# A hybrid attention and expert layer: query weights loaded in two transfers of 120 and 8 rows beside the gathers

## The chip, the cores and the metric

The kernel runs on one core of a Trainium2 chip. Its time is the device time of one execution in microseconds, as a median over runs. A core has five engines that take instructions (PE for matrix products, DVE, ACT and POOL for vectors, SP for nothing but transfers here) and 16 DMA engines that move the bytes of every transfer, whichever engine issued it.

## The reference

One layer over 256 tokens of width 2048, all in float32. The first part is a mixer (stick-breaking attention, and compressed, selected and windowed attention). The second part is a feed-forward layer that looks its weights up, and the change concerns it:

```python
def peer_ffn(h, w_query, sub_keys, expert_u, expert_v):   # 8 heads, 16 picks each
    ...
        qc = (xc @ w_query).reshape(C, PEER_HEADS, 2, half)
        s = jnp.einsum('chpd,hpnd->chpn', qc, sub_keys, preferred_element_type=jnp.float32)
        top_s, top_i = lax.top_k(s, PEER_TOPK)
    ...
        best_s, best_pos = lax.top_k(cand_s, PEER_TOPK)
        expert_idx = jnp.take_along_axis(cand_i, best_pos, axis=-1)
        g = jax.nn.softmax(best_s, axis=-1)
        u = expert_u[expert_idx]
        vv = expert_v[expert_idx]
        act = jax.nn.gelu(jnp.einsum('chkd,cd->chk', u, xc, preferred_element_type=jnp.float32))
        return jnp.einsum('chk,chkd->cd', (g * act).astype(vv.dtype), vv)
```

Each token takes 8 x 16 = 128 rows of 2048 numbers (8 KB) from each of two tables of 16384 rows.

## The kernel before

**The stages.** Up to about 470 us the kernel does the mixer: weights stream through four buffers `raw`, are split into two parts (`split_hi`, `split_lo`) and multiplied. Then comes the stage of the gathers, up to the end.

**The gathers.** Tokens lie on the 128 partitions, 256 tokens as two tiles. A pair of tile and head makes a "head", 16 heads with 16 picks each, so 256 picks. For a pick POOL issues one indirect transfer from `expert_u` (line 566) and, 18 picks later, one from `expert_v` (line 571): 512 gathers of 128 rows x 8 KB = 1 MB. They land in a ring of eight buffers (in the tensors `big` and `more_rows`). POOL issues a gather when the buffer's last content has been read (`ring_free`), in a fixed order. DVE multiplies a row of `u` with the token (line 1317). A row of `v` is weighted and added, its first 1024 columns by PE (line 1794) and the others by DVE (line 1335).

**The query weights.** `w_query` is 2048 x 2048, loaded by SP in 32 steps of 512 KB (`load_query`, line 429), each step into one buffer of 128 partitions x 4 KB. Steps 0 to 7 are loaded in the mixer, and steps 8 to 31 from a cycle of twelve buffers: four `raw`, four `spare` (over `split_hi` and `split_lo`), four `ahead` (in `big`). From step 8 on, a partition's 4 KB are two runs of 2 KB. PE uses the steps between the gathers' products (`queries`, line 1770), one every five picks, and a load waits until the step that its buffer held last has been used (`query_used`). Steps 16 to 31 carry the queries of later heads: 16 to 19 go to `ahead`, 20 to 23 to `raw`, 24 to 27 to `spare`, 28 to 31 to `ahead`.

**Semaphores.** Each buffer has its `query_loaded`, which a transfer raises by 16 when all of it has landed. PE waits on it in `query_here`.

**Small loads at the start.** ACT's queue issues the gains and tables, by code of this form, whose sources have 16, 8, 8, 1, 1, 32, 32 and 32 rows (norm2, sb_out, nsa_out, q_norm, k_norm, cmp_pe, the bias table, the one-hot table):

```python
            for src, row, n in ((norm2_g[0], G_NORM2, 16), (sb_out_g[0], G_MIX, 8),
                                (nsa_out_g[0], G_MIX + 8, 8), (q_norm_g[0], G_Q, 1), (k_norm_g[0], G_K, 1)):
                act.dma_start(gain_rows[row:row + n, :], src.rearrange("(a n) -> a n", n=P)).then_inc(sem("gains_loaded"), 16)
```

POOL's queue also loads a bias table in eight transfers (`big<-bias_dram`), each into 16 partitions, 12 KB a partition.

Of the kernel before, what the change touches and what calls it, by code (L numbers as in the profile page):

```python
# [14 lines left out]
P = 128  # L15
# [35 lines left out]
STEPS_PER_CHUNK = D * CHUNK // P // STEP  # L51
# [45 lines left out]
QUERY_FIRST = STEPS_PER_CHUNK  # L97
QUERY_CYCLE = 3 * RAW
QUERY_STEPS = W_CHUNKS * STEPS_PER_CHUNK
QUERY_AT = {12 + 2 * n: n for n in range(QUERY_FIRST)}  # L100
LAST_STEPS = SPLIT
PICKS = HEADS * TOPK
# [52 lines left out]
def layer(nc, x, norm1_g, w_in, cmp_pe, cmp_k_w1, cmp_k_w2, cmp_v_w1, cmp_v_w2, q_norm_g, k_norm_g,  # L155
          rel_bias_table, sb_out_g, nsa_out_g, w_out, norm2_g, peer_w_query, peer_sub_keys,
          peer_expert_u, peer_expert_v, onehot, out):
    with ExitStack() as ctx:
# [8 lines left out]
        def sem(name):  # L167
            if name not in sems:
                sems[name] = ctx.enter_context(nc.semaphore(name))
            return sems[name]  # L170
# [54 lines left out]
        def part(n, at=None):  # L225
# [86 lines left out]
        query_loaded = {n: sem(f"query_loaded_{n}") for n in  # L312
                        [k + str(i) for k in ("ahead", "raw", "spare") for i in range(RAW)] + ["pqt1", "pqt2", "pqt3", "rest0"]}
        query_used = sem("query_used")

        def query_name(n):

            if n < QUERY_FIRST:
                return ("ahead0", "ahead1", "ahead2", "ahead3", "pqt1", "pqt2", "pqt3", "rest0")[n]
            i = (n - QUERY_FIRST) % QUERY_CYCLE  # L320
            return ("raw", "spare", "ahead")[i // RAW] + str(i % RAW)

        def query_place(n):
            k, i = query_name(n)[:-1], int(query_name(n)[-1])
            if k == "pqt":
                return PQT[:, 4 * i:4 * i + 4, :].rearrange("p w n -> p (w n)")
            if k == "rest":
                return ring_rest
            return {"ahead": ahead, "raw": raw, "spare": spare}[k][:, i, :]

        def query_here(eng, n):

            eng.wait_ge(query_loaded[query_name(n)], 16 * sum(query_name(m) == query_name(n) for m in range(n + 1)))

        def row_here(eng, g):

# [44 lines left out]
        def _(sp):  # L381
            def load(slot, src, shape=None):
                dst = raw[:, slot, :]
                if shape:
                    dst = dst[:, 0:shape[0] * shape[1]].rearrange("p (a b) -> p a b", a=shape[0])
                sp.dma_start(dst, src).then_inc(raw_loaded[slot], 16)
# [35 lines left out]
            def load_query(n):  # L422
                c, q = divmod(n, STEPS_PER_CHUNK)
                if c:
                    src, a = wq_k[:, 2 * q:2 * q + 2, c * CHUNK:(c + 1) * CHUNK], 2
                else:
                    h, q = divmod(q, HEAD_STEPS)
                    src, a = wq_k[:, HEAD_K * q:HEAD_K * (q + 1), h * 2 * HD:(h + 1) * 2 * HD], HEAD_K
                sp.dma_start(query_place(n).rearrange("p (a b) -> p a b", a=a), src).then_inc(query_loaded[query_name(n)], 16)

            def load_cmp(s):
                place, signal, _ = cmp_place(s)
# [24 lines left out]
            for p, (c, n) in enumerate(OUT_ORDER):  # L457
                if p < RAW:
                    sp.wait_ge(cmp_used, (9 + p) // 2 * 2 + 2)
                else:  # L460
                    sp.wait_ge(split_done, SP_OUT + p - RAW + 1)
                load(p % RAW, wout_k[:, 2 * n:2 * n + 2, c * CHUNK:(c + 1) * CHUNK], (2, CHUNK))
                if p in QUERY_AT:
                    load_query(QUERY_AT[p])
                if p == 9:
                    sp.wait_ge(sem("nsa_out"), 1)
                    sp.dma_start(SK, peer_sub_keys[0].rearrange("h s n d -> n (h s) d")).then_inc(sem("keys_loaded"), 16)
                    sp.dma_start(gain_row2, norm2_g.broadcast_to([P, D])).then_inc(sem("gain_row_loaded"), 16)
            for n in range(QUERY_FIRST, QUERY_STEPS):
                m = n - QUERY_FIRST  # L470
                if m < RAW:
                    sp.wait_ge(split_done, SP_END - RAW + m + 1)
                elif m == RAW:
                    sp.wait_ge(split_free, SP_END + SPLIT)
                elif m >= QUERY_CYCLE:
                    sp.wait_ge(query_used, n - QUERY_CYCLE + 1)
                elif m >= 2 * RAW:
                    sp.wait_ge(query_used, m - 2 * RAW + 1)
                load_query(n)
# [902 lines left out]
        def _(pe):  # L1382
# [359 lines left out]
            def first_queries(h, t, bank, k0=0, k1=KC):  # L1742

                for k in range(k0, k1):
                    n = h * HEAD_STEPS + k // HEAD_K
                    if k % HEAD_K == 0:
                        query_here(pe, n)
                    if k % 4 == 0:
                        pe.wait_ge(sem(f"x1t_ready{t}"), k // 4 + 1)
                    for w in range(2):  # L1750
                        o = k % HEAD_K * 2 * HD + w * HD
                        a = (2 * h * t + w) * P
                        ins = pe.matmul(ps[:, bank, a:a + P], query_place(n)[:, o:o + HD], x1t[:, k, t * P:(t + 1) * P],
                                        start=k == 0 and w == 0 and not (t and h), stop=k == KC - 1, skip_group_check=True)
                    if t and k % HEAD_K == HEAD_K - 1:
                        ins.then_inc(query_used, 1)
                return ins

            def queries(c, n):

                m = c * STEPS_PER_CHUNK + n
                query_here(pe, m)
                if n == 0 and c > 1:
                    pe.wait_ge(sem("pq_ready"), c - 1)
                for j in range(2):
                    k = 2 * n + j
                    for w in range(4):
                        o = j * CHUNK + w * HD
                        acc = ps[:, 4 + w // 2, w % 2 * T:(w % 2 + 1) * T]
                        ins = pe.matmul(acc, query_place(m)[:, o:o + HD], x1t[:, k, :], start=k == 0 and w % 2 == 0, stop=k == KC - 1, skip_group_check=True)  # L1770
                ins.then_inc(query_used, 1)
# [78 lines left out]
```

## Time and profile before

| | |
|---|---|
| median of 3 runs | 1790.71 us (1790.18 to 1791.24) |
| the profiled execution's own time | 1789.9 us |
| its span, first to last instruction | 1788.2 us |
| busy in the span: PE, DVE, POOL, ACT | 1253.8, 1287.5, 844.2, 348.2 us |
| bytes moved | 634.42 MB, mean 355 GB/s |

The span is what the rows are measured in, counted from its start. The profiled execution's time is 1.7 us more than its span, and 0.8 us less than the median of the runs. "DMA share" is the mean busy share of the 16 DMA engines, so one engine that works alone shows as 1/16 = 0.06. Packets that overlap at their edges make it a little over 1.00 when all work. A transfer is cut into packets, and each DMA engine that takes part adds a packet of 4 bytes that raises the semaphore.

### The profile page before, as it was taken

How to read it: one execution, taken by the hardware profiler on the slowest of the kernel's cores; microseconds unless marked ns; L12 is line 12 of the kernel's file. 1: busy time of each engine (PE TensorE's matmuls, PEld its weight loads, DVE VectorE, ACT ScalarE, POOL GpSimd, SP SyncE). 2: the span in 40 equal slices, each digit the busy share in tenths (PEclk: the TensorE clock that was granted, in tenths of full speed). 3: DMA queues.
4: the chain of work that ended last, by engine and by line, in shares of the span. 5: the costliest groups of instructions: out<-in, count | busy, mean ns of one | idle time of the engine just before them, and what ended most of it. 6: DMA issues, size and time to landing. Idle time of an engine off the chain costs nothing.

```text
span 1788.2 us, 12841 instructions
## 1 busy us (share of the span) xinstructions
PE 1253.8 (70%) x3962; PEld 699.0 (39%) x3962; DVE 1287.5 (72%) x1747; ACT 348.2 (19%) x643; POOL 844.2 (47%) x546
## 2 busy tenths in 40 slices
PE   7999999999916655567666566666655555565557
PEld 6888787878913321123233122233311111121122
DVE  5455655556697777877778787877878787877774
ACT  4333443644001111101011011101111111101001
POOL 0000000000475556575566666656667665676553
PEclk9999999999968877778788777888887787767779
DMA  6786547167699999999999999999999999999997
GB/s 207 215 209 194 162 139 230 64 202 237 258 417 419 420 421 421 422 419 420 420 422 421 422 415 422 421 421 421 422 422 421 422 414 421 417 408 423 422 421 316
DMA packets 131360, 634.42 MB, mean 355 GB/s; under 512 B 13490, under 2 KB 26372, under 8 KB 65508
## 3 DMA queue, kind: packets, MB, share of 16 engines
q0 software_dynamic: 74384, 538.74, 72.9%
q1 hardware_dynamic: 56704, 94.85, 17.2%
q8 instruction: 29, 0.48, 0.1%
q14 instruction: 31, 0.25, 0.0%
q10 hardware_dynamic: 212, 0.10, 0.0%
HBM read 631.29 MB, written 2.36 MB: 354 GB/s over the span
## 4 chain that ended last, share of the span: by engine, by line
DMA 48%; PE 33%; issue 6%; DVE 6%; POOL 5%; ACT 1%; POOLq 0%; SPq 0%; DVEq 0%; ACTq 0%
DMA big<-in_peer_expert_v,pick_row 25%; DMA big<-in_peer_expert_u,pick_row 9%; PE ps L1794 9%; DMA more_rows<-in_peer_expert_v,pick_row 7%; DMA more_rows<-in_peer_expert_u,pick_row 6%; PE ps L1402 6%; PE ps L1404 6%; PE ps L1403 6%; PE ps L1770 2%; POOL more_rows L571 2%; POOL big L571 2%; DVE big L1317 1%; POOL big L566 1%; DVE more_rows L1317 1%; POOL more_rows L566 1%
## 5 line engine op out<-in xcount | busy, mean ns | idle before, releaser
L1794 PE MATMUL ps<-big,diag 128*128 128x512 f32 x512 | 350.1, 821 | 255.0 <-DMA big<-in_peer_expert_v,pick_row 255.0
L1794 PE MATMUL ps<-more_rows,diag 128*128 128x512 f32 x512 | 347.6, 816 | 253.5 <-DMA more_rows<-in_peer_expert_v,pick_row 180.6
L1317 DVE CUSTOM_DVE_ANT_0 big<-big 128x2048 f32<-128x2048 f32 x128 | 293.4, 2292 | 124.6 <-DMA big<-in_peer_expert_u,pick_row 123.2
L1317 DVE CUSTOM_DVE_ANT_0 more_rows<-more_rows,big 128x2048 f32<-128x2048 f32 x128 | 293.2, 2291 | 110.9 <-DMA more_rows<-in_peer_expert_u,pick_row 110.9
L571 POOL DMA_INDIRECT more_rows<-in_peer_expert_v,pick_row x128 | 226.9, 1773 | 197.0 <-PE ps L1794 142.9
L571 POOL DMA_INDIRECT big<-in_peer_expert_v,pick_row x128 | 218.7, 1709 | 177.6 <-PE ps L1794 134.0
L1794 PEld LDWEIGHTS ps<-more_rows,diag 128*128 128x128 f32 x512 | 113.0, 242 | 474.9 <-DMA more_rows<-in_peer_expert_v,pick_row 300.1
L1794 PEld LDWEIGHTS ps<-big,diag 128*128 128x128 f32 x512 | 112.0, 240 | 472.5 <-DMA big<-in_peer_expert_v,pick_row 382.4
L833 DVE TENSOR_TENSOR split_lo<-raw,split_hi 128x1024 fp32r<-128x1024 f32 x120 | 146.9, 1225 | 155.1 <-ACT split_hi L595 125.6
L791 ACT ACTIVATE diag<-ident,pick_w 128x128 f32<-128x128 f32 x256 | 96.6, 397 | 822.1 <-PE ps L1794 590.3
L566 POOL DMA_INDIRECT big<-in_peer_expert_u,pick_row x128 | 187.3, 1463 | 60.0 <-issue 35.1
L566 POOL DMA_INDIRECT more_rows<-in_peer_expert_u,pick_row x128 | 189.7, 1482 | 49.5 <-issue 36.7
L1402 PE MATMUL ps<-split_hi,ht 128*128 128x512 f32 x472 | 188.8, 400 | 6.2 <-DVE split_lo L833 6.2
L1404 PE MATMUL ps<-split_hi,ht 128*128 128x512 f32 x472 | 185.3, 393 | 0.0
L1403 PE MATMUL ps<-split_lo,ht 128*128 128x512 f32 x472 | 185.0, 392 | 0.0
L1335 DVE SCALAR_TENSOR_TENSOR big<-more_rows,pick_w,big 128x1024 f32<-128x1024 f32 x128 | 163.9, 1281 | 26.5 <-DMA more_rows<-in_peer_expert_v,pick_row 24.9
L1335 DVE SCALAR_TENSOR_TENSOR big<-big,pick_w 128x1024 f32<-128x1024 f32 x128 | 163.6, 1278 | 19.7 <-DMA big<-in_peer_expert_v,pick_row 19.7
L515 POOL TENSOR_TENSOR small<-small 128x2 f32<-128x2 f32 (+4 forms) x8 | 10.7, 1339 | 331.9 <-DVE small L913 137.1
L595 ACT ACTIVATE split_hi<-raw 128x1024 fp32r<-128x1024 f32 x98 | 103.8, 1059 | 150.5 <-PE ps L1404 148.9
L1402 PEld LDWEIGHTS ps<-split_hi,ht 128*128 128x128 f32 x472 | 89.3, 189 | 32.9 <-DVE split_lo L833 6.0
L1404 PEld LDWEIGHTS ps<-split_hi,ht 128*128 128x128 f32 x472 | 89.1, 189 | 19.6
L1403 PEld LDWEIGHTS ps<-split_lo,ht 128*128 128x128 f32 x472 | 89.5, 190 | 15.4
(239 smaller groups left out, 978.2 us busy)
## 6 DMA issues: line engine op xcount, KB each, us to landing
raw<-in_w_in SPq DMA_DIRECT2D x88, 512.0 KB, 3.7
raw<-in_w_out SPq DMA_DIRECT2D x32, 512.0 KB, 4.9
big<-in_peer_w_query SPq DMA_DIRECT2D x16, 512.0 KB, 8.6
raw<-in_peer_w_query SPq DMA_DIRECT2D x8, 512.0 KB, 7.3
spare<-in_peer_w_query SPq DMA_DIRECT2D x8, 512.0 KB, 8.9
big<-in_x SPq DMA_DIRECT2D x4, 512.0 KB, 8.1
raw<-in_cmp_k_w SPq DMA_DIRECT2D x4, 512.0 KB, 6.6
raw<-in_cmp_v_w SPq DMA_DIRECT2D x4, 512.0 KB, 4.9
```

What stands on the lines that cost most here:

```text
L566: pool.indirect_dma_start(ring[g % RING], None, u_table, bass.IndirectOffsetOnAxis(pick_row[:, m:m + 1], 0)).then_inc(gathered[g % RING], 16)
L571: pool.indirect_dma_start(ring[g % RING], None, v_table, bass.IndirectOffsetOnAxis(pick_row[:, m - LAG:m - LAG + 1], 0)).then_inc(gathered ...
L595: act.activation(split_hi[:, s % SPLIT, :], raw[:, s % RAW, :], ACT.Copy).then_inc(hi_done, 1)
L791: act.activation(diag[:, m % DIAGS, :], ident[:, :], ACT.Copy, scale=pick_w[:, m:m + 1]).then_inc(sem("diag_made"), 1)
L833: dve.tensor_tensor(split_lo[:, slot % SPLIT, 0:width], raw[:, slot, 0:width], split_hi[:, slot % SPLIT, 0:width].bitcast(F32), ALU.subtra ...
L1317: dve.tensor_tensor_reduce(row, row, XN[:, place_of(m // TOPK)[0], :], 1.0, 0.0, ALU.mult, ALU.add, pick_dot[:, m:m + 1]).then_inc(dotted, 1)
L1335: dve.scalar_tensor_tensor(out=v, in0=row[:, V_PE:D], scalar=pick_w[:, m:m + 1], in1=v, op0=ALU.mult, op1=ALU.add).then_inc(added, 1)
L1402: pe.matmul(acc[t], h_h, w_h, start=k == 0, stop=False)
L1403: pe.matmul(acc[t], h_h, w_l, start=False, stop=False)
L1404: ins = pe.matmul(acc[t], h_l, w_h, start=False, stop=k == KC - 1)
L1770: ins = pe.matmul(acc, query_place(m)[:, o:o + HD], x1t[:, k, :], start=k == 0 and w % 2 == 0, stop=k == KC - 1, skip_group_check=True)
L1794: ins = pe.matmul(psf[:, t * V_PE + c:t * V_PE + c + 512], diag[:, m % DIAGS, :], row[:, c:c + 512], start=m == first, stop=m == picks_to( ...
```

## The change

Steps 16 to 31 of the query weights are loaded in two transfers in place of one: rows 0 to 119, and rows 120 to 127 of the same buffer. The source, the destination, the bytes and the wait ahead of the first are as before. The wait of PE counts 32 for such a step in place of 16.

```diff
+QUERY_BESIDE = 2 * STEPS_PER_CHUNK
+ROWS_A = P - P // 16
...
+        def query_parts(n):
+
+            return 2 if n >= QUERY_BESIDE else 1
+
         def query_here(eng, n):
 
-            eng.wait_ge(query_loaded[query_name(n)], 16 * sum(query_name(m) == query_name(n) for m in range(n + 1)))
+            eng.wait_ge(query_loaded[query_name(n)], sum(16 * query_parts(m) for m in range(n + 1) if query_name(m) == query_name(n)))
...
-                sp.dma_start(query_place(n).rearrange("p (a b) -> p a b", a=a), src).then_inc(query_loaded[query_name(n)], 16)
+                dst = query_place(n).rearrange("p (a b) -> p a b", a=a)
+                for rows in (slice(0, P),) if query_parts(n) == 1 else (slice(0, ROWS_A), slice(ROWS_A, P)):
+                    sp.dma_start(dst[rows], src[rows]).then_inc(query_loaded[query_name(n)], 16)
```

On SP, the end of its queue before: the loads of steps 8 to 31, then the stores of the output.

```order
L429 DMA raw<-in_peer_w_query 128x2x512 [waits split_done] x4
L429 DMA spare<-in_peer_w_query 128x2x512 [waits split_free]
L429 DMA spare<-in_peer_w_query 128x2x512 x3
L429 DMA big<-in_peer_w_query 128x2x512 [waits query_used] x4
L429 DMA raw<-in_peer_w_query 128x2x512 [waits query_used] x4
L429 DMA spare<-in_peer_w_query 128x2x512 [waits query_used] x4
L429 DMA big<-in_peer_w_query 128x2x512 [waits query_used] x4
L483 DMA out<-big 128x2048 [waits added,out_ready]
```

The same place with the change (its line 437 is line 429 of before), from step 12 to step 21:

```order
L437 DMA spare<-in_peer_w_query 128x2x512 [waits split_free]
L437 DMA spare<-in_peer_w_query 128x2x512 x3
L437 DMA big<-in_peer_w_query 120x2x512 [waits query_used]
L437 DMA big<-in_peer_w_query 8x2x512
L437 DMA big<-in_peer_w_query 120x2x512 [waits query_used]
L437 DMA big<-in_peer_w_query 8x2x512
L437 DMA big<-in_peer_w_query 120x2x512 [waits query_used]
L437 DMA big<-in_peer_w_query 8x2x512
L437 DMA big<-in_peer_w_query 120x2x512 [waits query_used]
L437 DMA big<-in_peer_w_query 8x2x512
L437 DMA raw<-in_peer_w_query 120x2x512 [waits query_used]
L437 DMA raw<-in_peer_w_query 8x2x512
```

Each of the 16 loads has become two that stand one behind the other, and the wait stands on the first alone; nothing else of SP's queue moved.

On PE, where the first of these steps (16, in `ahead0`) is used between two products of gathered rows, with the change:

```order
L1802 MATMUL ps<-more_rows,diag 128x512 [waits diag_made,gathered5]
L1802 MATMUL ps<-more_rows,diag 128x512
L1778 MATMUL ps<-big 128x256 [waits pq_ready,query_loaded_ahead0]
L1778 MATMUL ps<-big 128x256 x7
L1802 MATMUL ps<-big,diag 128x512 [waits diag_made,gathered7]
```

The rows of before are the same five with the lines 1794 and 1770: no instruction of PE moved, and only the count that it waits for is another.

## Rows read from the trace of the kernel before

**Rows 1.** The page, bytes moved in each fortieth of the span.

```profile
GB/s 207 215 209 194 162 139 230 64 202 237 258 417 419 420 421 421 422 419 420 420 422 421 422 415 422 421 421 421 422 422 421 422 414 421 417 408 423 422 421 316
```

**Rows 2.** Windows: start:end, length, engines' busy us, PEclk, DMA share, GB/s.

```profile
474.00:481.00 7.00, 7.00 (x65) 7.00 (x64) 5.12 (x8) 0.09 (x1) 5.78 (x5) 1.00 0.99 371
481.00:492.00 11.00, 11.00 (x79) 10.41 (x78) 8.25 (x16) 0.88 (x3) 9.77 (x6) 1.00 1.02 412
...
525.00:1772.00 1247.00, 767.38 (x1393) 300.58 (x1393) 973.23 (x1257) 142.73 (x330) 780.63 (x490) 0.78 1.01 420
```

**Rows 3.** The chain that ended last, its last pieces in time.

```profile
1764.61 0.22 POOLq L158
1764.83 16.98 DMA big<-in_peer_expert_v,pick_row
1781.81 0.04 issue
1781.85 2.00 PE ps L1794 x4
```

**Rows 4.** Windows of 1 us before the last gather's landing.

```profile
1772.00:1773.00 1.00, 1.00 (x3) 0.52 (x4) 1.00 (x1) 0.00 (x0) 0.00 (x0) 1.00 1.04 434
1773.00:1774.00 1.00, 0.98 (x3) 0.15 (x1) 0.26 (x1) 0.00 (x0) 0.00 (x0) 1.00 0.71 295
1774.00:1775.00 1.00, 0.54 (x2) 0.30 (x3) 0.56 (x1) 0.40 (x1) 0.00 (x0) 1.00 0.37 156
1775.00:1776.00 1.00, 1.00 (x4) 0.38 (x2) 0.73 (x1) 0.00 (x0) 0.00 (x0) 1.00 0.06 25
...
1780.00:1781.00 1.00, 1.00 (x4) 0.30 (x2) 0.65 (x1) 0.00 (x0) 0.00 (x0) 1.00 0.06 25
1781.00:1782.00 1.00, 0.52 (x2) 0.15 (x2) 0.17 (x1) 0.00 (x0) 0.00 (x0) 1.00 0.02 8
```

**Rows 5.** DMA queues from 540 to 860 us: packets, MB, share.

```profile
DMA packets 20064, 134.53 MB, mean 420 GB/s; under 512 B 2110, under 2 KB 2110, under 8 KB 4158
...
q0 software_dynamic: 17879, 130.24, 97.9%
q1 hardware_dynamic: 2176, 4.19, 3.5%
q8 instruction: 3, 0.05, 0.1%
q14 instruction: 6, 0.05, 0.0%
```

**Rows 6.** The page, DMA queue of ACT's small loads.

```profile
q10 hardware_dynamic: 212, 0.10, 0.0%
```

**Rows 7.** DMA issues: KB each, median us from issue to landing.

```profile
raw<-in_w_in SPq DMA_DIRECT2D x88, 512.0 KB, 3.7
...
big<-bias_dram POOLq DMA_DIRECT2D x8, 192.0 KB, 5.8
...
out<-big SPq DMA_DIRECT2D x2, 512.0 KB, 2.6
```

**Rows 8.** What SP's queue waited for, 440 to 1788 us.

```profile
SPq L482 <- DVE big L1335: 792.2, 1, 792.2
SPq L429 <- PE ps L1770: 388.3, 12, 147.2
```

**Rows 9.** Line 429: duration of the issues; issue to landing.

```profile
L429 SPq DMA_DIRECT2D raw<-in_peer_w_query x8: 367/368/368, 442.5 to 542.5; - x8
...
DMA to landing us min/median/max: 3.5/8.8/25.5
```

**Rows 10.** Line 1770: all that PE sat idle for ahead of it.

```profile
issue: 15.8, 42
```

## The prediction

> **What bounds the kernel now.** I first read the bytes moved over the span. From the twelfth of forty slices to the last but one they stand at about 420 GB/s, and before that at 260 GB/s or less [rows 1]. So from about 480 us on the transfers fill something. The windows say what: over the 1247 us from 525 to 1772 the DMA share is 1.01 at 420 GB/s, while PE is busy for 767 us of them, DVE for 973 and POOL for 781 [rows 2]. All 16 DMA engines work without a pause, and each moves 420 / 16 = 26.3 GB/s. The three engines wait for them.
>
> The next question is whether the 16 engines are done at the same time. The ring lets POOL issue gathers well ahead: the last one is issued at 1764.8 and lands at 1781.8, 17.0 us later [rows 3], which is the time of 17.0 x 420 / 1049 = 6.8 gathers of 1.049 MB. With so much queued, an engine that has more to do than the others falls behind them without making them idle, and this shows only when the queue runs dry. It does so at the end: the DMA share is 1.04 at 1772, 0.71 at 1773, 0.37 at 1774, and from 1775 to 1781 it is 0.06 in each window, then 0.02 [rows 4]. 0.06 is one engine of 16, and 25 GB/s is one engine's pace. So one DMA engine works alone for 6 us and a third (0.02 x 16 = 0.32 us of the last window), 6.3 us in all. The last gather is complete only with its share, PE's last product starts right behind it, and the 6.4 us up to the end of the span (product, sum, store) hang on it [rows 3]. **The end of this kernel is set by the total work of one DMA engine, which is 6.3 us more than that of any other.** Of the other 15, about 0.71 x 16 = 11 still work at 1773 to 1774, and about 0.37 x 16 = 5 or 6 up to nearly 1775 [rows 4]. So a handful of them is only just ahead of the 6.3 us.
>
> **What a load of query weights weighs.** Between 540 and 860 us the hardware queue q1 moved 2176 packets and 4.19 MB, which is 8 loads of 512 KB, 272 packets each [rows 5]. A load has 256 runs of 2 KB, so 16 packets are left over, one per DMA engine that takes part: each engine carries a sixteenth, 8 rows, 32 KB. By bytes that is 32.8 KB / 26.3 GB/s = 1.25 us of the engine's time. By the queue's share it is 0.035 x 320 us / 8 = 1.4 us [rows 5]. I take 1.3 us, so a row costs 0.16 us on its engine.
>
> **What the change does to each DMA engine.** How do 120 and 8 rows fall on 16 engines? The small loads of ACT's queue answer for few rows. Their sources have 16 + 8 + 8 + 1 + 1 + 32 + 32 + 32 = 130 rows, one packet each, and the queue shows 212 packets [rows 6]. So 82 are closing packets. Sixteen for each of eight loads would be 128. 16 + 8 + 8 + 1 + 1 + 16 + 16 + 16 is exactly 82: a load of 8 rows uses 8 engines, a row each, and a load of 1 row one. The number of engines is the largest up to 16 that divides the rows evenly, which for 120 is 15, of 8 rows each. No row before shows a load of 120, so this is inferred. With it, one DMA engine gets nothing of these 16 loads, eight engines get 9 rows in place of 8, and seven stay as they were.
>
> [...] No view here numbers the engines. [...]
>
> **The sum, if the spared engine is the one that works alone.** Its work falls by 16 x 1.3 = 20.8 us, far more than 6.3, so it is no longer last. Then the end is set by the next ones. They gain nothing, as they were never idle. Eight of fifteen are heavier by one row in each of 16 loads: 16 x 0.16 = 2.6 us. Of the 5 or so that finish at about 1775, it is nearly sure that one at least is among these eight. So the last gather lands 6.3 - 2.6 = **3.7 us** earlier. Against its own time the profiled execution would go from 1789.9 to 1786.2. The median of the runs stands 0.8 above it: 1790.7 - 3.7 = **1787.0**. If none of the late ones were among the eight, the gain would be the full 6.3 (1784.4). With 1.4 us a load the added part is 2.8, with 1.25 it is 2.5.
>
> **What costs nothing, and its cover.** SP issues 16 more transfers at 0.37 us each [rows 9]. It stood waiting for PE for 388 us in these loads [rows 8], and nothing but the output's stores is queued behind. Without that cover it would be 6 us. Closing packets: 23 for 16 a load, of 4 bytes, left out. PE now waits for two transfers. It never stood waiting for a query load: all its idle time ahead of line 1770 is "issue" [rows 10], while loads land after 8.8 us in the median and 25.5 at most [rows 9] and are issued whole turns of the cycle ahead. The landing would have to come tens of us later before PE saw it. The tail behind the last gather is not touched.
>
> **Unknown: what 8 rows in a bunch cost.** All 32 KB of the second transfer go into 8 neighbouring partitions, from 8 engines at once. The lower bound is the row's bytes, 0.16 us. The nearest rows for few partitions are the bias loads: 192 KB into 16 partitions take 5.8 us, while 512 KB over 128 partitions take 3.7, and 2.6 for a store on idle engines [rows 7]. Taking 2.6 - 1.25 = 1.35 us as what is not moving, the bias load needs 4.4 us for 12 KB a partition, so 4 KB a partition might need 1.5 us, and 16 x 1.5 = 24 us on the engines that carry it. I take the value near the lower end: the bias load pushes 12 KB from each engine, this one 4 KB, and in two packets that stand between gathers' packets for other partitions. The other end stays in the range of the slower case.
>
> **The rivals.**
> - *The spared engine is not the lonely one* (0.28). [...] Then the lonely engine is one of the eight (+2.6 us, 1793.3) or of the seven (nothing, 1790.7).
> - *The 8-row bunch holds its engines up, slower* (0.15). Place: the eight engines that carry rows 120 to 127, and whichever writes those partitions for the gathers. At 0.4 us a row in place of 0.16, the sum is 6.3 - 6.4, no gain; from 0.62 us a row on the kernel is slower by over 0.2%. At half of the upper bound, 0.75 us, it is 16 x 0.75 - 6.3 = +5.7: 1796.4; at the bound +17.7: 1808.4. For it speaks the bias load; against it, the short bunch.
> - *The split changes no engine's load* (0.05): 120 rows go over 16 engines as well. Then 1790.7, the added rows and closing packets being spread. ACT's 82 packets speak against it. [...]
> - *As summed* (0.52), 1787.0, with its own range of 1784.4 to 1789.5.
>
> **How the numbers follow.** This kernel's measurement tells a change from none at about 0.2%, 3.6 us, so my 3.7 stands on the line. Of 0.52 for the sum I give somewhat over two thirds to 3.6 or more, as the seven unburdened engines can only help: 0.37 faster, with a little for a larger spared load than I think, 0.39. Same: the rest of the sum, the rival of the other engine and the fifth: 0.40. Slower: the bunch, and the other engine with a little of the bunch: 0.21. The range runs from the full 6.3 us gained, 1784.4, to 1794.5, the other engine with its 2.6 us and some delay, and leaves out most of the bunch's case.
>
> **What would show it.** In the profile after: from 540 to 860 us q1 shows 8 x (240 + 15 + 16 + 8) = 2232 packets (2304 if all 16 engines take part in both). The 6 us at DMA share 0.06 ahead of the last landing are gone, and instead several engines stop within 1 to 3 us of each other, with about 8 of them (share 0.5) last. 420 GB/s in the stage stays, or rises by some tenths of a percent. SP's waits stay, and PE still waits for no query load. If the share of 0.06 stays as long as now, or longer by 2.6 us, the spared engine was another. If GB/s dips around the query loads (490 to 545, 566 to 645, 792 to 873 us) it is the bunch. The prediction is wrong above all if the lonely engine is not the one spared.

## The result, and the profile after

The change makes the kernel slower: 1822.91 us (median of 6 runs, 1821.85 to 1823.51) against 1790.43 us (1790.18 to 1791.24), a ratio of 1.0178 with a 95% interval of 1.0167 to 1.0188. That is 32.5 us, or 2.0 us for each of the 16 steps that were cut. The profiled execution of after took 1823.5 us, its span 1821.8.

First the question on which the prediction hung: is one DMA engine still alone at the end? The windows of 1 us of the kernel after, ahead of its last gather's landing (columns as in [rows 4]):

```profile
1806.00:1807.00 1.00, 1.00 (x4) 0.38 (x2) 0.86 (x1) 0.00 (x0) 0.00 (x0) 1.00 1.08 451
1807.00:1808.00 1.00, 0.58 (x2) 0.00 (x0) 0.00 (x0) 0.38 (x1) 0.00 (x0) 1.00 0.57 238
1808.00:1809.00 1.00, 0.92 (x2) 0.49 (x3) 0.94 (x1) 0.02 (x1) 0.00 (x0) 1.00 0.20 82
1809.00:1810.00 1.00, 1.00 (x3) 0.19 (x1) 0.34 (x1) 0.00 (x0) 0.00 (x0) 1.00 0.08 33
...
1814.00:1815.00 1.00, 0.98 (x3) 0.15 (x1) 0.26 (x1) 0.00 (x0) 0.00 (x0) 1.00 0.06 25
1815.00:1816.00 1.00, 0.55 (x2) 0.31 (x3) 0.56 (x1) 0.00 (x0) 0.00 (x0) 1.00 0.00 0
```

It is, for about the same 6 us. And the chain of after ends as before, in the same three pieces of 16.98, 0.04 and 2.00 us as in [rows 3]:

```profile
1798.43 16.98 DMA big<-in_peer_expert_v,pick_row
1815.41 0.04 issue
1815.45 2.00 PE ps L1802 x4
```

The packet records show such a lone engine at work. From 1775.19 to 1781.35 us of the kernel before, 20 packets of 8 KB stand one behind the other. Each is 0.309 to 0.318 us long and is followed by the next 0.003 to 0.004 us before its end. The same overlaps show where all engines work and the share is a little over 1.00: over the 1247 us of [rows 2], 16 packets are in flight for 80% of the time and 17 or more for 20%. Behind the fourth, the twelfth and the last of them stands a packet of 4 bytes, at 1776.42, 1778.88 and 1781.35, and 0.45 to 0.46 us after each a semaphore is raised. The last of these, at 1781.81, is the gather's landing.

So the tail is not where the time went. The windows of the kernel after, first the time in which the 16 steps are loaded and what follows, then 8 us between two loads, 8 us in a load, and 8 us behind it:

```profile
490.00:950.00 460.00, 256.95 (x514) 112.28 (x514) 343.04 (x473) 46.16 (x106) 243.59 (x164) 0.73 1.01 394
950.00:1805.00 855.00, 525.31 (x920) 197.62 (x918) 665.14 (x841) 97.86 (x226) 541.96 (x338) 0.79 1.01 419
...
576.00:584.00 8.00, 8.00 (x24) 4.74 (x23) 5.81 (x6) 0.40 (x1) 3.67 (x4) 0.81 1.02 422
586.00:594.00 8.00, 1.98 (x4) 0.68 (x4) 4.58 (x7) 2.27 (x5) 4.68 (x4) 0.92 1.03 340
596.00:604.00 8.00, 5.91 (x7) 1.55 (x6) 5.21 (x4) 0.80 (x2) 2.42 (x2) 0.57 1.01 419
```

The same stretches of the kernel before, the last one with a load in it:

```profile
490.00:915.00 425.00, 252.20 (x512) 109.58 (x510) 338.26 (x471) 45.77 (x105) 258.72 (x163) 0.76 1.02 420
...
570.00:578.00 8.00, 3.33 (x6) 1.37 (x7) 5.20 (x6) 2.27 (x5) 4.02 (x4) 0.89 1.02 416
```

Three things stand in them. The DMA share is 1.01 to 1.03 in all: by the records the 16 engines never pause. Behind 950 us the pace is 419 GB/s, against 420 before, and the kernels hardly differ there. And while a cut step is loaded, the pace falls from 422 to 340 GB/s, where the uncut load left it at 416. Over 460 us, 394 in place of 420 GB/s is 460 x 26 / 420 = 28 us of the 32.5.

The two windows with a load in them also tell what takes the time. Their DMA queues (packets, MB, share), first of before from 570 to 578 us, then of after from 586 to 594 us:

```profile
q0 software_dynamic: 386, 2.79, 84.2%
q1 hardware_dynamic: 272, 0.52, 17.3%
```

```profile
q0 software_dynamic: 304, 2.21, 82.3%
q1 hardware_dynamic: 262, 0.51, 20.5%
```

A packet of the gathers (q0) takes 0.842 x 16 x 8 / 386 = 0.28 us of an engine before and 0.35 us after, one of the load (q1) 0.081 and 0.100 us, closing packets counted in. Both take about 1.24 times as long: the loss is in the packets themselves, the gathers' as well as the load's.

On the whole page, q1 of before stands in the first of the fences below and q1 of after in the second, where the query loads are in 480 KB and 32 KB and the small loads as before:

```profile
q1 hardware_dynamic: 56704, 94.85, 17.2%
```

```profile
q1 hardware_dynamic: 56816, 94.85, 16.6%
...
q10 hardware_dynamic: 212, 0.10, 0.0%
```

That is 112 packets more, 7 a step: 15 + 8 closing packets in place of 16. The records have them as packets of 4 bytes: q1 has 2928 of these before and 3040 after, and q10 has 82 in both. The deal on 15 and on 8 engines was read rightly. (From 540 to 860 us it shows 1980 packets, not the 2232 forecast, since only about seven of the steps fall into these 320 us now.) PE's idle time ahead of its query products is still only "issue", and SP still waits for PE for some 400 us in these loads:

```profile
issue: 16.1, 42
```

```profile
SPq L437 <- PE ps L1778: 403.2, 11, 147.4
```

### The profile page after: what moved, and what is told of

Read it like the earlier page. It is cut to its first block, busy times and chain, and to the rows that moved or that the text cites. A ratio compares the mean times of both kernels' runs of the same rounds, so it can differ in the third digit from the quotient of the medians.

```text
span 1821.8 us, 12857 instructions
## 1 busy us (share of the span) xinstructions
PE 1260.8 (69%) x3962; PEld 701.5 (39%) x3962; DVE 1288.4 (71%) x1747; ACT 348.3 (19%) x643; POOL 824.1 (45%) x546
## 4 chain that ended last, share of the span: by engine, by line
DMA 50%; PE 31%; issue 6%; POOL 6%; DVE 5%; ACT 1%; POOLq 0%; SPq 0%; DVEq 0%; ACTq 0%
DMA big<-in_peer_expert_v,pick_row 24%; DMA big<-in_peer_expert_u,pick_row 11%; PE ps L1802 8%; DMA more_rows<-in_peer_expert_v,pick_row 7%; DMA more_rows<-in_peer_expert_u,pick_row 7%; PE ps L1410 6%; PE ps L1412 6%; PE ps L1411 6%; POOL more_rows L579 2%; POOL big L579 2%; POOL more_rows L574 1%; POOL big L574 1%; PE ps L1778 1%; DVE more_rows L1325 1%; DVE big L1325 1%
## 5 line engine op out<-in xcount | busy, mean ns | idle before, releaser
L1802 PE MATMUL ps<-more_rows,diag 128*128 128x512 f32 x512 | 359.6, 841 | 295.5 <-DMA more_rows<-in_peer_expert_v,pick_row 205.1
L1802 PE MATMUL ps<-big,diag 128*128 128x512 f32 x512 | 343.3, 807 | 239.7 <-DMA big<-in_peer_expert_v,pick_row 239.7
L579 POOL DMA_INDIRECT more_rows<-in_peer_expert_v,pick_row x128 | 213.5, 1668 | 218.0 <-PE ps L1802 166.1
L579 POOL DMA_INDIRECT big<-in_peer_expert_v,pick_row x128 | 222.9, 1742 | 187.9 <-PE ps L1802 134.6
L574 POOL DMA_INDIRECT big<-in_peer_expert_u,pick_row x128 | 179.7, 1404 | 74.2 <-issue 34.1
L574 POOL DMA_INDIRECT more_rows<-in_peer_expert_u,pick_row x128 | 184.9, 1444 | 57.5 <-issue 36.1
```

The lines of the kernel that those rows point to most:

```text
L574: pool.indirect_dma_start(ring[g % RING], None, u_table, bass.IndirectOffsetOnAxis(pick_row[:, m:m + 1], 0)).then_inc(gathered[g % RING], 16)
L579: pool.indirect_dma_start(ring[g % RING], None, v_table, bass.IndirectOffsetOnAxis(pick_row[:, m - LAG:m - LAG + 1], 0)).then_inc(gathered ...
L1802: ins = pe.matmul(psf[:, t * V_PE + c:t * V_PE + c + 512], diag[:, m % DIAGS, :], row[:, c:c + 512], start=m == first, stop=m == picks_to( ...
```

## The experiments

Each was timed beside the kernel before on the same chip. A ratio is that to the kernel before with its 95% interval, a difference in us is the ratio less 1, times 1790.5. The short diffs are against the kernel after, where nothing else is said, and show only the lines that matter.

The expectations below speak of three theories. A: it matters which DMA engine writes which partitions, and the 120 rows are dealt in another way. B: only the bunch of 8 rows costs. C: the mere number of transfers costs. Where an expectation says which rows or partitions an engine gets, that is my assumption: the traces show how many engines take part in a transfer, by its closing packets, and never which ones.

**1. By columns.** Two transfers a step, but each of all 128 rows.

```diff
-                for rows in (slice(0, P),) if query_parts(n) == 1 else (slice(0, ROWS_A), slice(ROWS_A, P)):
-                    sp.dma_start(dst[rows], src[rows]).then_inc(query_loaded[query_name(n)], 16)
+                for cols in (slice(0, a),) if query_parts(n) == 1 else (slice(0, 1), slice(1, 2)):
+                    sp.dma_start(dst[:, cols], src[:, cols]).then_inc(query_loaded[query_name(n)], 16)
```

> Each of the 16 steps goes in two transfers of all 128 rows, the first 2 KB of a partition and the second 2 KB: two transfers and 32 closing packets a step, but each DMA engine writes the rows that it writes in one transfer. Theories A and B: as before the change, 1790 to 1792 us. Theory C: as the change, about 1823 us.

Measured: 1791.67 us, ratio 1.0006 (0.9996 to 1.0015). With 32 closing packets a step in place of 16 (q1 has 56960 packets) the time is the same, so the number of transfers costs nothing here; theory C falls.

**2. Halves.** Rows 0 to 63 and 64 to 127, in place of 120 and 8.

```diff
+                for rows in (slice(0, P),) if query_parts(n) == 1 else (slice(0, P // 2), slice(P // 2, P)):
```

> Each of the 16 steps goes in two transfers of rows 0 to 63 and 64 to 127: 16 engines take part in each, 4 rows apiece. Theory A (who writes which partitions matters): slower than before, as a half of the partitions takes all the writes; from 1800 to 1830 us. Theory B (only a bunch of 8 partitions hurts) and theory C with little cost: 1790 to 1793 us.

Measured: 1817.65 us, ratio 1.0150 (1.0133 to 1.0167), +27 us. No small bunch is in it, all 16 engines take part (q1 has 56960 packets, 16 a step more than before), and it costs nearly as much as the change. Theory B alone falls.

**3 and 4. Two runs that told nothing.** They were meant to leave one of the two transfers out. I set the number of parts to 1 for the sake of PE's wait, and the loop took the same number to mean one transfer of all rows, so both kernels were the kernel before.

```diff
-            return 2 if n >= QUERY_BESIDE else 1
+            return 1 if n >= QUERY_BESIDE else 1
...
+                for rows in (slice(0, P),) if query_parts(n) == 1 else (slice(0, ROWS_A),):
```

> The second transfer of each of the 16 steps (rows 120 to 127) is left out, so PE multiplies old values there; the transfer of 120 rows stays. Theory A (the 120 rows fall on 15 DMA engines in another deal than 128 rows do, and their writes get in the way of the gathers' writes): nearly all of the 32.5 us stay, 1818 to 1823 us. Theory B (the bunch of 8 rows into 8 neighbouring partitions holds 8 engines up, 2 us a step): the loss goes with it, 1787 to 1791 us. Theory C (the mere number of transfers and closing packets): also about 1790 us.

> The first transfer of each step (rows 0 to 119) is left out, only the 8 rows are loaded. Every DMA engine then has 7 or 8 rows less in 16 steps, 18 to 21 us less work than before. Theory A: about 1770 to 1774 us, the bunch costing little. Theory B: the 2 us a step stay on the engines with the bunch, about 1802 us.

Measured: 1790.86 us (1.0002, 0.9992 to 1.0011) and 1792.24 us (1.0005, 0.9995 to 1.0014). Their pages show it: 56704 packets on q1 and query loads of 512 KB only. They serve as two controls: these equal kernels agree within 0.05%.

**5. Only the 120 rows**, with the slip mended (the choice now goes by the step, and the other 8 rows are left out).

```diff
+                for rows in (slice(0, P),) if n < QUERY_BESIDE else (slice(0, ROWS_A),):
```

> In each of the 16 steps only rows 0 to 119 are loaded, in one transfer; PE multiplies old values in the other 8 partitions. Theory A (the 120 rows are dealt to 15 DMA engines in another way than 128 are to 16, and their writes get in the way of the gathers' writes): nearly all of the 32.5 us stay, 1815 to 1823 us. Theory B (the bunch of rows 120 to 127 is what costs): the loss is gone, 1787 to 1791 us. The mere number of transfers is excluded already by the split by columns.

Measured: 1813.60 us, ratio 1.0122 (1.0104 to 1.0140), +22 us, with less to move. In a load, the pace of this kernel is that of after:

```profile
580.00:588.00 8.00, 1.98 (x4) 0.68 (x4) 5.15 (x7) 2.29 (x5) 4.32 (x3) 0.91 1.03 344
```

**6. Only the 8 rows** 120 to 127, the 120 left out.

```diff
+                for rows in (slice(0, P),) if n < QUERY_BESIDE else (slice(ROWS_A, P),):
```

> In each of the 16 steps only rows 120 to 127 are loaded, and PE multiplies old values in the other 120 partitions. Each DMA engine has 7 or 8 of its 8 rows less to move, 16 x 7 x 0.16 = 18 us at least. Theory A: 1770 to 1774 us. Theory B: 2 us a step on the engines of the bunch come on top of it, 1795 to 1805 us.

Measured: 1779.39 us, ratio 0.9927 (0.9911 to 0.9944). That is between what the two theories gave. The next run gives the zero from which the 8 rows can be priced.

**7. Neither**, the 16 steps not loaded at all.

> Neither transfer of the 16 steps is made, PE multiplies old values. Every DMA engine has 16 x 1.3 = 21 us less to move than before, and so has the one that works alone: 1769 to 1772 us. The difference to the run with only rows 120 to 127 (1779.4) is what the bunch costs; if this run is also at 1779, the bunch costs nothing and my price of a load is too high.

Measured: 1768.19 us, ratio 0.9877 (0.9860 to 0.9893), -22.0 us. So a whole uncut load costs 22.0 / 16 = 1.4 us, as priced. This run is the zero from which every cut can be priced: (its difference to the kernel before + 22.0) / 16.

**8. Quarters and eighths** of neighbouring rows, four transfers of 32 and eight of 16.

> Each step in four transfers of 32 rows one behind the other. Theory A1 (what counts is how many DMA engines write into the same group of neighbouring partitions at once, two here as with halves of 64): as with halves, 1815 to 1820 us. Theory A2 (what counts is how few partitions a transfer covers): clearly more than with halves, 1835 us or above. Number of transfers: 4 a step, which by columns cost nothing at 2.

> Each step in eight transfers of 16 rows, a row per DMA engine: by theory A1 four DMA engines write into the same group of neighbouring partitions at once, clearly more than with 64 or 32 rows, 1840 to 1880 us. If it stays at 1815 to 1820, neither A1 nor A2 holds, and the loss is a fixed one for any cut of the rows.

Measured: 1819.08 us, ratio 1.0156 (1.0139 to 1.0173); and 1842.22 us, ratio 1.0285 (1.0268 to 1.0302). Quarters cost what halves do, so theory A2 falls; eighths cost far more. The stretch of the loads, of the kernel with eighths:

```profile
490.00:950.00 460.00, 247.51 (x501) 109.30 (x500) 329.09 (x461) 44.36 (x100) 228.68 (x157) 0.74 1.02 377
```

**9. Even and odd rows**, two transfers of 64.

```diff
+                for rows in (slice(0, P),) if query_parts(n) == 1 else (slice(0, P, 2), slice(1, P, 2)):
```

> Each step in two transfers of 64 rows, the even and the odd ones. Theory A1 (DMA engines get blocks of consecutive rows, so still two of them write into the same group of partitions at once): as with halves of 64, 1815 to 1820 us. Theory A3 (a transfer that covers all partitions evenly costs nothing): 1790 to 1793 us.

Measured: 1790.41 us, ratio 1.0001 (0.9991 to 1.0011). Nothing, where 64 neighbouring rows cost 27 us. Theory A1 as I had put it forecast a loss here, for I took each engine to get a block of consecutive rows; that part of it fell.

**10. 120 rows as 60 even and 60 odd ones**, rows 120 to 127 left out, and **11. only rows 0 to 111**, rows 112 to 127 left out.

> Rows 0 to 119 of each step in two transfers, the 60 even and the 60 odd ones; rows 120 to 127 left out. 15 DMA engines take part in each, 4 rows apiece. Theory D (taking part of only 15 DMA engines is what costs, 2.8 us a step in place of 1.4): as with 120 rows in one transfer, 1812 to 1816 us. Theory E (blocks of eight consecutive rows keep the writes in a half of the partitions at a time, and even rows spread them as in the run with 64 even and 64 odd rows): 1789 to 1793 us.

> Only rows 0 to 111 of each step, in one transfer: 16 DMA engines, 7 rows apiece, rows 112 to 127 left out. Fair share by the run without loads: 1768.2 + 16 x 1.4 x 7/8 = 1787.8 us. Theory D: that, 1786 to 1790 us, as all 16 take part. Theory E: 7 consecutive rows are not the deal of a full transfer, slower, 1800 to 1812 us.

Measured: 1811.03 us, ratio 1.0112 (1.0096 to 1.0129), and 1803.94 us, ratio 1.0072 (1.0055 to 1.0089). The first is as dear as 120 rows in one; theory E, that even and odd rows spread any load, falls. The second is dear with 16 engines taking part (its q1 has 56192 packets, 32 a step fewer than the kernel before, which are the data of 16 rows alone, so there are still 16 closing packets), so theory D, by which 112 rows should have been cheap, falls as well. What is left is a matter of which rows a transfer takes.

**12. 8 rows apart** (0, 4 to 28), and **13. moved on by one group** (4, 8 to 32); nothing else of the 16 steps is loaded in either.

> Only 8 rows of each step as in the run with rows 120 to 127 alone (1779.4), but rows 0, 4, 8 to 28. If the bunch costs because eight DMA engines write into neighbouring partitions at once: 1769 to 1773 us. If any transfer of 8 rows costs 0.7 us: 1778 to 1781 us.

> Only 8 rows of each step, rows 4, 8 to 32: as in the run with rows 0, 4 to 28 (1772.8 us) the eight rows lie in eight different groups of four partitions, but each DMA engine is moved on by one group. Theory F (a load is cheap where each DMA engine writes the partitions that are its own in the gathers, and dear where it writes another's): dearer, 1776 to 1781 us. Theory G (it is enough that no two DMA engines write into the same group at once): the same, 1771 to 1774 us.

Measured: 1772.81 us, ratio 0.9895 (0.9878 to 0.9911), and 1773.23 us, ratio 0.9899 (0.9883 to 0.9916). Apart, 8 rows cost about 0.2 us a step; neighbours (run 6) 0.56, with intervals that just touch. Theory F falls at the price that it was given, and by the times G stands.

The packet records of the traces are finer than the times. A gather's packet of 8 KB takes 0.314 us when nothing disturbs it. Around the load of one step these packets together take 0.0 us longer than that with rows 0, 4 to 28, 0.5 us with rows 4, 8 to 32, and 7.0 us with rows 120 to 127 (medians of nine loads, summed over the engines). So which eight rows they are does count, 0.06 us a row, but little beside the 0.9 us a row of neighbours. With 112 rows it is 13 us, 0.12 us a row, with 120 rows 20 us, with eighths 49 us, and with the uncut load of 128 rows 0.6 us.

**14. Quarters apart**, four transfers of the rows r, r+4, r+8 and so on.

```diff
+                for rows in (slice(0, P),) if n < QUERY_BESIDE else [slice(r, P, 4) for r in range(4)]:
```

> Each step in four transfers of 32 rows, rows r, r+4, r+8 and so on, nothing left out. [...]

Measured: 1790.82 us, ratio 0.9999 (0.9990 to 1.0009). I had forecast no loss, 1789 to 1793 us, and so it is, where four transfers of 32 neighbouring rows took 1819. The stretch of the loads is back at the old pace:

```profile
490.00:915.00 425.00, 248.67 (x508) 108.66 (x506) 338.29 (x466) 46.16 (x106) 265.95 (x165) 0.77 1.02 420
```

**15 to 17. Which engine works alone.** The kernel before, with a transfer of 15, 8 or 7 rows of 7936 bytes from DRAM to DRAM behind each of the last 16 query loads. The lines of the run with 15:

```diff
+                if m >= 2 * RAW:
+                    sp.dma_start(spill[n, :, 0:1984], u_table[n * 16:n * 16 + 15, 0:1984]).then_inc(spilled, 16)
```

> The kernel before, and behind each of the last 16 query loads one more transfer on SP's queue, 15 rows of 7936 bytes from one table in DRAM to a spare place in DRAM. If 15 rows use 15 DMA engines, each of them gets 16 x 0.30 = 4.8 us more work and one none. If the engine that works alone at the end is the one left out: as before, 1790 to 1792 us, for the others have 6.3 us to spare. If it is one of the 15: 1794 to 1797 us.

> As the run with 15 more rows, but 8 rows, so on 8 DMA engines. If the engine that works alone is one of these eight: 1794 to 1797 us. If it is none of them: 1790 to 1792 us. [...]

> [...] The engine that works alone was among the eight. [...]

Measured: 1794.16 us, ratio 1.0019 (1.0009 to 1.0029), +3.4 us; 1796.98 us, 1.0025 (1.0015 to 1.0035), +4.5; 1794.83 us, 1.0022 (1.0012 to 1.0032), +3.9. A packet of 7936 bytes takes 0.300 us in the median, 16 of them 4.8 us. All three runs agree with these 4.8 us, expected when the lonely engine is among those loaded, and none with no change. q1 has 57184 packets with 15 rows and 56960 with 8, so 15 and 8 engines take part. The page's q1 of the last has 56928 packets:

```profile
q1 hardware_dynamic: 56928, 95.74, 17.0%
```

That is 224 more than before, 16 x (7 rows + 7 closing packets): 7 engines take part. If the lonely engine were not among them, their 4.8 us more would have stayed within the 6.3 us, the time would not have moved, and the stretch alone would have shrunk to 1.5 us. It is as long as ever, from 1784 to the landing in the window of 1790:

```profile
1784.00:1785.00 1.00, 1.00 (x4) 0.38 (x2) 0.82 (x1) 0.00 (x0) 0.00 (x0) 1.00 0.10 41
1785.00:1786.00 1.00, 0.54 (x2) 0.00 (x0) 0.00 (x0) 0.00 (x0) 0.00 (x0) 1.00 0.06 25
...
1789.00:1790.00 1.00, 1.00 (x4) 0.38 (x2) 0.75 (x1) 0.00 (x0) 0.00 (x0) 1.00 0.06 25
1790.00:1791.00 1.00, 0.53 (x3) 0.06 (x1) 0.07 (x1) 0.00 (x0) 0.00 (x0) 1.00 0.02 8
```

So the engine that works alone is one of the seven. What this reading doesn't exclude is an extra transfer that slows all 16 engines alike by 0.2 us. More bytes did not cost more (15 rows 3.4 us, 7 rows 3.9, each within 1.8), and more transfers cost nothing in runs 1, 9 and 14, which both speak against it; no run loaded engines without the lonely one. That the one spared by 120 rows is not the lonely one shows in the kernel after itself, where one engine is still alone for 6 us.

All cuts together, price of a step by the same sum. Each is uncertain by 0.1 to 0.2 us, and the zero that all have in common by 0.2. The engines are counted by the closing packets on q1; the rows of each are an estimate, the rows of the transfer over its engines.

| load of a step | us a step | DMA engines, rows each |
|---|---|---|
| 128 rows | 1.4 | 16, 8 |
| 64 even, 64 odd | 1.4 | 16, 4 + 4 |
| 4 x 32, every fourth | 1.4 | 16, 2 x 4 |
| 128 rows by columns | 1.4 | 16, 8 |
| 120 | 2.7 | 15, 8 |
| 60 even, 60 odd | 2.6 | 15, 4 + 4 |
| 112 | 2.2 | 16, 7 |
| 64 + 64 | 3.1 | 16, 4 + 4 |
| 4 x 32 neighbours | 3.1 | 16, 2 x 4 |
| 8 x 16 neighbours | 4.6 | 16, 1 x 8 |
| 8 neighbours | 0.56 | 8, 1 |
| 8 apart | 0.2 | 8, 1 |
| 120 + 8, the change | 3.4 | 15 and 8 |

120 alone and 8 alone add up to 3.3, the change's own 3.4.

## Why the prediction was wrong

**What bounds the kernel: right.** DMA engines without a pause, one of them alone for the last 6 us, the tail hanging on it. The run without the 16 loads is shorter by just their bytes' time (22.0 us for a forecast of 21), as in a kernel bound by its DMA engines.

**How many engines 120 and 8 rows fall on: right**, 15 and 8, by the packet counts. The same count gives 16 engines for 128, 112, 64, 32 and 16 rows, 15 for 60 and 15, and 7 for 7. The sum also took the eight engines to be among the fifteen, whence its 2.6 us; no run shows that. What the kernel after shows in its place is a tail of about 6 us as before, and a loss of 32.5 us.

**"If the spared engine is the one that works alone": wrong.** That the spared engine is likelier to be the lonely one than chance has it was my estimate, and no row or run shows it. The step failed by my own rival, to which I gave 0.28: the kernel after still has one engine alone for 6 us, and the runs with 15, 8 and 7 more rows agree. Sparing an engine that is not the last gives nothing, and by that alone the kernel would have come to 1790.7 or 1793.3.

**The price of a row, 0.16 us for every row wherever it goes: this is the step that made the error.** The sum took 120 rows to cost each of their 15 engines what 8 rows of 128 did, 1.3 us, and asked only which engine is relieved. Measured, a load of 120 rows costs 2.7 us in place of 1.4, and the lonely engine is behind the others by the same 6 us as before, so all of them lose alike. I had written of that load only that it leaves one engine out, and never asked whether the others still write as before. With the spared rows left out altogether the kernel is still 22 us above the kernel before.

**The 8-row bunch: a price of its own right, the size off.** I took 0.16 us and gave 1.5 us as the other end; it is 0.56 (0.2 if the rows are apart), and the gathers' packets around it take 7.0 us longer (0.0 if the rows are apart). It accounts for 16 x 0.56 = 9 us of the 32. The rival had the sign and a part of the size, yet put the whole loss in the smaller transfer. The sign that I had set for it, a dip of GB/s around the query loads, came, but the 120 rows alone dip to 344 GB/s (run 5), so this sign could not tell the two apart.

**SP's issues, the closing packets and PE's wait at nothing: right.** Two or four transfers a step cost nothing when their rows are spread (ratios 1.0006, 1.0001 and 0.9999, runs 1, 9 and 14).

**What the rule may be.** The costs are measured, the reading of them is my estimate. By the packet counts 16 engines take part in each transfer of 64, 32 or 16 neighbouring rows: an engine for every four, two and one of the partitions that it covers, and the step costs 3.1, 3.1 and 4.6 us. The same 64 and 32 rows a transfer, spread over all 128 partitions, cost 1.4 us in runs 9 and 14, and one transfer of 128 rows 1.4 us. So what may count is how many engines write into the same few neighbouring partitions at once.

For 120, 60 and 112 rows this alone doesn't do. They are spread over nearly all partitions, and cost 2.7, 2.6 and 2.2 us where 7/8 of 1.4 would be 1.2 for 112. Their 15 engines of 8 or 4 rows and 16 engines of 7 rows may write other rows than those that an engine has in a transfer of 128, as in the gathers, and the packet records of runs 11 and 13 show a price for some such thing (0.12 and 0.06 us a row). Which part it has in the other cuts is open.

What is shown is the table, that neither the number of transfers nor that of engines explains it, and that the packets of the gathers get longer (0.28 to 0.35 us in the windows with a load). Which rows an engine gets, and that engines crowd each other where they write, is argued; no view here names an engine or a partition of a packet. Every cut by rows also changed which rows of the source are read at once, and no run changed the one without the other, so a cause on the side of the reads is not excluded. Why one engine has 6 us more to do than the others stays open too.

No version here beats the kernel before: the cuts that cost nothing spare no engine, and the engine to spare is not the one that 120 rows leave out.

## What to carry to other kernels

Where the DMA engines are the bound, as here at 420 GB/s, a transfer's price need not be its bytes alone: the same 512 KB took 1.4 to 4.6 us. Beside a saturated stream like this one, try a load at all 128 partitions first, or one cut by columns or by every second or fourth row (1790.41 to 1791.67 us here), and not one cut into blocks of neighbouring rows (1817.65 to 1842.22 us). Before taking work off "the slow engine", find out which one it is, with a few rows of extra traffic on different sets of engines, one of which leaves the suspect out. A DMA share over 1.00 on both sides of a change (1.02 and 1.01 here) hides such a loss; the bytes per second in the windows of the loads show it (416 and 340 GB/s), and so does the share of a queue divided by its packets (0.28 and 0.35 us).

## What the runs showed of the hardware that I had not expected

- Beside a full stream, 64 neighbouring rows and the other 64 take 3.1 us a step, 64 even and 64 odd rows 1.4 us: the same bytes, count and sizes.
- A load of 120 rows takes 2.7 us beside that stream and one of 128 rows 1.4 us; eight rows more make it cheaper.
- All through a load of 120 + 8 rows the DMA engines count as busy (share 1.03) while the pace falls from 422 to 340 GB/s, and a packet of the gathers takes 0.35 us in place of 0.28.
- Eight single rows beside that stream cost the gathers' packets 0.0 us with rows 0, 4 to 28, 0.5 us one group of four further, and 7.0 us with rows 120 to 127.
- Eight transfers of 16 neighbouring rows cost 51 us over 16 steps (1842.22 us) against the uncut load.
